# Four column blocks of 256 for the last gate, all behind the second MLP, its sum, product, add and squares by piece, and the spatial mixer by halves

### What is the reference?

```python
def adaln(c, w_ada, b_ada):
    mod = jax.nn.silu(c) @ w_ada + b_ada
    mod = mod.reshape(c.shape[0], N_MOD, D_MODEL)[:, :, None, :]
    return [mod[:, i] for i in range(N_MOD)]

def odd_mixer(h, w_in, g_v, b_v, w_s, b_s, w_out):
    ...
    z = h @ w_in
    u, v = z[..., :D_C], z[..., D_C:]
    v = layernorm(v, g_v, b_v)
    ...
    s = jnp.einsum('hts,bnshd->bnthd', ws, vc) + b_s[:, :L].T[None, None, :, :, None]
    y = u * s.reshape(B, T, D_C)
    return y @ w_out, v

def trunk(...):
    for l in range(DEPTH):
        sh1, sc1, gt1, sh2, sc2, gt2 = adaln(c, w_ada[l], b_ada[l])
        h = rmsnorm(x, g_mix[l]) * (1 + sc1) + sh1
        ...
        x = x + gt1 * out
        h = rmsnorm(x, g_ffn[l]) * (1 + sc2) + sh2
        f = jnp.square(jax.nn.relu(h @ w_ffn1[l])) @ w_ffn2[l]
        x = x + gt2 * f
    return rmsnorm(x, g_final), ...
```

### What was edited?

All four blocks of the last gate now stand behind the second MLP, so the block that stood between SC2 and that MLP is gone from there; the number of blocks stays 134. Each block holds 256 columns of the gate over all 1024 rows of the weight. The last one comes as two transfers of 128 columns. The gate is made in five pieces (256, 256, 256, 128 and 128 columns): for each one TensorE makes the row sums (32 matmuls of 64 or 32 columns), VectorE adds the bias, TensorE spreads the rows, VectorE multiplies and adds to `x`, and ScalarE squares. In the odd layer the statistics of `v` are taken after two of the four blocks of `in_u`, `v`, the spatial matmuls and the products with `u` go by halves of 512 columns, two instead of three blocks of SH2 stand ahead of the transposes of `y`, and the last block of SC2 is multiplied behind the transposes of the normalised `x`. ScalarE splits the first block of the last MLP after both halves of `h` instead of between them.

```diff
-LATE = 3
+LATE = 4
 FF = 4 * D
...
             *ada(1, SC1), *gate1[:2], *four("in_v")[:2], *gate1[2:], *four("in_v")[2:], *four("in_u"), *ada(1, SH2),
-            *four("out_c"), *ada(1, SC2), *ada(1, GT2)[:1], *ffn_order(1), *late]
+            *four("out_c"), *ada(1, SC2), *ffn_order(1), *late]
...
              (("yt", 0), "T0"), (("yt", 1), "T1"), ("out_c", "Y"),
...
+LATE_PIECES = ((0, 256), (256, 256), (512, 256), (768, 128), (896, 128))
...
         u_ready, v_ready, y_ready = sem("u_ready"), sem("v_ready"), sem("y_ready")
...
-                def rows(n, k, half, src, width, first=False):
-                    for grp in range(GROUPS):
-                        at_ = src + grp * width
-                        mm = nc.tensor.matmul(out[32 * grp:32 * grp + 32, half, 0:P], cT[:, k, :],
-                                              raw[:, n % RING, at_:at_ + P], start=first, stop=(k == KT - 1),
-                                              skip_group_check=True)
-                    return mm
-                def spread(half):
-                    pe.wait_ge(late_rows, half + 1)
+                def rows(i, n, at_):
+                    width = LATE_PIECES[i][1] // GROUPS
+                    if i >= 2:
+                        pe.wait_ge(late_rows, i - 1)
+                    for k in range(KT):
+                        for grp in range(GROUPS):
+                            src = at_ + (k * GROUPS + grp) * width
+                            mm = nc.tensor.matmul(out[32 * grp:32 * grp + 32, i % 2, 0:width], cT[:, k, :],
+                                                  raw[:, n % RING, src:src + width], start=(k == 0), stop=(k == KT - 1),
+                                                  skip_group_check=True)
+                    mm.then_inc(late_full, 1)
+                def spread(i):
+                    lo, width = LATE_PIECES[i][0] // GROUPS, LATE_PIECES[i][1] // GROUPS
+                    pe.wait_ge(late_rows, i + 1)
                     for grp in range(GROUPS):
                         part = slice(32 * grp, 32 * grp + 32)
-                        mm = nc.tensor.matmul(late_gates[:, grp, half * P:(half + 1) * P], sel[part, :],
-                                              gate_rows[part, 1, half * P:(half + 1) * P], start=True, stop=True,
-                                              skip_group_check=True)
+                        mm = nc.tensor.matmul(late_gates[:, grp, lo:lo + width], sel[part, :], gate_rows[part, 1, lo:lo + width],
+                                              start=True, stop=True, skip_group_check=True)
                     mm.then_inc(late_gate, 1)
-                n = BLOCK_OF[("late", 0)]
-                raw_landed(pe, n)
-                for kk in range(2):
-                    for half in range(2):
-                        mm = rows(n, 2 + kk, half, kk * D + half * P, GW, kk == 0)
-                mm.then_inc(block_used, 1)
-                n = BLOCK_OF[("late", 1)]
-                raw_landed(pe, n)
-                for kk in range(4):
-                    mm = rows(n, 4 + kk, 0, kk * BANK, P)
-                mm.then_inc(late_full, 1)
-                n = BLOCK_OF[("late", 2)]
-                raw_landed(pe, n)
-                for kk in range(2):
-                    rows(n, 4 + kk, 1, kk * BANK, P)
-                spread(0)
+                for c in range(LATE):
+                    n = BLOCK_OF[("late", c)]
+                    raw_landed(pe, n)
+                    rows(c, n, 0)
+                    spread(c)
                 pe.wait_ge(late_second, 16)
-                for kk in range(2, 4):
-                    mm = rows(n, 4 + kk, 1, kk * BANK, P)
-                mm.then_inc(late_full, 1)
-                spread(1)
+                rows(LATE, n, D)
+                spread(LATE)
...
             pe.wait_ge(ws_masked, 1)
-            pe.wait_ge(v_ready, 1)
             for i in range(HEADS):
+                if i % 4 == 0:
+                    pe.wait_ge(v_ready, i // 4 + 1)
                 mm = nc.tensor.matmul(out[:, i // 4, i % 4 * P:(i % 4 + 1) * P], ws_t[:, i, :], v[:, i * P:(i + 1) * P],
                                       start=True, stop=True, skip_group_check=True)
+                if i == 3:
+                    mm.then_inc(spatial_half, 1)
             give("spatial", mm)
             gate(1, GT1, 2)
-            ada(1, SH2, 0, 3)
-            pe.wait_ge(y_ready, 1)
+            ada(1, SH2, 0, 2)
             for b in range(2):
+                pe.wait_ge(y_ready, b + 1)
                 transposes(("yt", b), [u[:, k * P:(k + 1) * P] for k in range(4 * b, 4 * b + 4)], P)
-            ada(1, SH2, 3, 4)
-            piece_ready(("yt", 1))
-            projection("out_c", (h_hi, h_lo))
-            ada(1, SC2)
-            ada(1, GT2, 0, 1)
+            ada(1, SH2, 2, 4)
+            piece_ready(("yt", 0))
+            projection("out_c", (h_hi, h_lo), lambda: piece_ready(("yt", 1)))
+            ada(1, SC2, 0, 3)
             norm_transposes(N_FFN1, xn)
+            ada(1, SC2, 3, 4)
             ffn(1, N_FFN1)
...
             four_hi("in_v")
-            four_hi("in_u")
+            four_hi("in_u", 0, 3)
             std(N_V)
+            four_hi("in_u", 3, 4)
             full(act, "in_u")
...
             norm_pieces_hi(N_FFN1, 0)
-            half_hi(("ffn1", 1, 0, 0), 0)
             norm_pieces_hi(N_FFN1, 1)
-            half_hi(("ffn1", 1, 0, 0), 1)
-            ffn_hi(1, 1, AHEAD)
+            ffn_hi(1, 0, AHEAD)
             ffn(1)
...
-            squares, with_eps = [stat[:, N_FINAL, i:i + 1] for i in (14, 17)], stat[:, N_FINAL, 18:19]
-            for b in range(2):
-                act.wait_ge(x_added, 2 * len(GATED) - 1 + b)
-                cols = slice(b * BANK, (b + 1) * BANK)
-                own.step(sc.activation(xn[:, cols], x[:, cols], ACT.Square, scale=D ** -0.5, accum_out=squares[b]))
-                own.after()
-                if b == 0:
-                    own.step(sc.activation(with_eps, squares[0], ACT.Identity, bias=eps[:, :]))
+            last = len(LATE_PIECES) - 1
+            squares = [stat[:, N_FINAL, i:i + 1] for i in range(last + 1)]
+            so_far = [eps[:, :], *[stat[:, N_FINAL, 6 + i:7 + i] for i in range(last)]]
+            for i, (lo, width) in enumerate(LATE_PIECES):
+                act.wait_ge(x_added, 2 * len(GATED) - 1 + i)
+                cols = slice(lo, lo + width)
+                own.step(sc.activation(xn[:, cols], x[:, cols], ACT.Square, scale=D ** -0.5, accum_out=squares[i]))
+                own.after()
+                if i < last:
+                    own.step(sc.activation(so_far[i + 1], squares[i], ACT.Identity, bias=so_far[i]))
             own.after()
-            sc.activation(stat[:, N_FINAL, 15:16], squares[1], ACT.Sqrt, bias=with_eps).then_inc(added_ready, 1)
+            sc.activation(stat[:, N_FINAL, 15:16], squares[last], ACT.Sqrt, bias=so_far[last]).then_inc(added_ready, 1)
             act.wait_ge(rstd_ready, 1)
...
-                def rows(half):
-                    cols = slice(half * P, (half + 1) * P)
-                    dve.wait_ge(late_full, half + 1)
-                    dv.tensor_tensor(gate_rows[:, 1, cols], at("late")[:, half, 0:P], gate_rows[:, 1, cols], ALU.add)\
+                def rows(i):
+                    lo, width = LATE_PIECES[i][0] // GROUPS, LATE_PIECES[i][1] // GROUPS
+                    cols = slice(lo, lo + width)
+                    dve.wait_ge(late_full, i + 1)
+                    dv.tensor_tensor(gate_rows[:, 1, cols], at("late")[:, i % 2, 0:width], gate_bias[:, 3, cols], ALU.add)\
                       .then_inc(late_rows, 1)
-                def product(half, cols):
-                    dve.wait_ge(sum_copied, half + 1)
-                    dve.wait_ge(late_gate, half + 1)
-                    own.step(dv.tensor_tensor(xn[:, cols].rearrange("p (g n) -> p g n", g=GROUPS),
-                                              late_gates[:, :, half * P:(half + 1) * P],
-                                              xn[:, cols].rearrange("p (g n) -> p g n", g=GROUPS), ALU.mult))
+                def product(i):
+                    lo, width = LATE_PIECES[i]
+                    dst = xn[:, lo:lo + width].rearrange("p (g n) -> p g n", g=GROUPS)
+                    dve.wait_ge(sum_copied, lo // BANK + 1)
+                    dve.wait_ge(late_gate, i + 1)
+                    own.step(dv.tensor_tensor(dst, late_gates[:, :, lo // GROUPS:(lo + width) // GROUPS], dst, ALU.mult))
                     own.after()
                 rows(0)
-                product(0, FIRST)
-                rows(1)
-                add(FIRST)
-                product(1, SECOND_BANK)
-                add(SECOND_BANK)
+                for i, (lo, width) in enumerate(LATE_PIECES):
+                    product(i)
+                    if i + 1 < len(LATE_PIECES):
+                        rows(i + 1)
+                    add(slice(lo, lo + width))
...
```

(70 more changed lines are left out.)

### What does the profiler show before the change?

The page is one execution under the profiler, slowest core; times in us unless marked ns, Lnnn a source line. Parts: engine busy times, 40 slices in busy tenths (PEclk is TensorE's granted clock), DMA queues, the critical chain, the costliest instruction groups (busy, mean ns, idle before and its releaser), DMA issues.

```text
span 440.2 us, 7309 instructions; the slowest of 8 cores (437.2 to 440.2 us)
## 1 busy us (share of the span) xinstructions
PE 366.5 (83%) x2321; PEld 269.0 (61%) x2321; DVE 297.4 (68%) x413; ACT 243.1 (55%) x300; POOL 36.9 (8%) x94
## 2 busy tenths in 40 slices
PE   1454999987766999989999997857958999999992
PEld 0132679855435778867776464644736878878781
DVE  1327678774526888787885546754777789899764
ACT  1104572673306697786783336415335897888842
POOL 8630007500000000000000000000000000000000
PEclk9985999999966999999999679968886999999996
DMA  7999999999999999999999999999999999999981
GB/s 226 328 339 331 346 345 339 350 299 322 340 339 342 341 345 342 346 337 336 319 351 337 351 343 342 343 341 334 341 332 333 348 339 339 342 342 337 336 280 49
DMA packets 20879, 143.86 MB, mean 327 GB/s; under 512 B 2481, under 2 KB 2737, under 8 KB 3817
## 3 DMA queue, kind: packets, MB, share of 16 engines
q1 hardware_dynamic: 20426, 142.75, 95.7%
q0 software_dynamic: 272, 0.38, 0.2%
q10 hardware_dynamic: 144, 0.26, 0.2%
HBM read 142.48 MB, written 0.90 MB: 326 GB/s over the span
## 4 chain that ended last, share of the span: by engine, by line
DMA 56%; PE 29%; DVE 7%; issue 3%; ACT 2%; SPq 1%; DVEq 0%; ACTq 0%
DMA raw<-in_stream 56%; PE psum L615 24%; DVE w_lo L1037 2%; PE psum L538 1%; SPq L387 1%; PE psum L788 1%; PE psum L513 1%; ACT w_hi L818 1%; PE psum L630 1%; PE psum L552 1%; DVE h_lo L1131 0%; PE psum L567 0%; DVE x L1147 0%; DVE h L1124 0%; DVE h L1247 0%
## 5 line engine op out<-in xcount | busy, mean ns | idle before, releaser
L1037 DVE TENSOR_TENSOR w_lo<-raw,w_hi 128x1024 fp32r<-128x1024 f32 x172 | 203.0, 1221 | 57.8 <-ACT w_hi L818 52.1
L818 ACT ACTIVATE w_hi<-raw 128x1024 fp32r<-128x1024 f32 x172 | 175.6, 1054 | 94.7 <-DMA raw<-in_stream 61.2
L615 PE MATMUL psum<-w_hi,h_hi 128*128 128x512 f32 x248 | 103.8, 418 | 31.3 <-DVE w_lo L1037 31.0
L615 PE MATMUL psum<-w_lo,h_hi 128*128 128x512 f32 x248 | 100.7, 406 | 0.0
L615 PE MATMUL psum<-w_hi,h_lo 128*128 128x512 f32 x248 | 100.3, 404 | 0.0
L615 PEld LDWEIGHTS psum<-w_hi,h_hi 128*128 128x128 f32 x248 | 49.2, 198 | 51.1 <-issue 41.2
L538 PE MATMUL psum<-raw,cT 128*32 128x256 f32 x720 | 53.0, 439 | 25.0 <-DMA raw<-in_stream 25.0
L615 PEld LDWEIGHTS psum<-w_hi,h_lo 128*128 128x128 f32 x248 | 48.9, 197 | 11.0
L615 PEld LDWEIGHTS psum<-w_lo,h_hi 128*128 128x128 f32 x248 | 49.2, 198 | 9.5
L538 PEld LDWEIGHTS psum<-raw,cT 128*32 128x32 f32 x720 | 23.7, 122 | 51.1 <-issue 42.1
L615 PE MATMUL psum<-w_hi,ft_hi 128*128 128x512 f32 x96 | 38.6, 402 | 3.4 <-DVE w_lo L1037 3.3
(11 more groups left out here) (138 smaller groups left out, 275.1 us busy)
## 6 DMA issues: line engine op xcount, KB each, us to landing
raw<-in_stream SPq DMA_DIRECT2D x133, 1024.0 KB, 9.3
raw<-in_stream SPq DMA_DIRECT2D x2, 512.0 KB, 8.4
x<-in_x SPq DMA_DIRECT2D x1, 512.0 KB, 7.6
ws_t<-in_ws_t SPq DMA_DIRECT2D x1, 512.0 KB, 26.3
w_pool<-in_w_pool SPq DMA_DIRECT2D x1, 256.0 KB, 23.6
out_y<-xn SPq DMA_DIRECT2D x1, 256.0 KB, 2.4
out_y<-xn ACTq DMA_DIRECT2D x1, 256.0 KB, 2.7
slot<-in_slot SPq DMA_DIRECT2D x1, 197.0 KB, 33.9
```

Of the source, the lines that this page charges most:

```text
L615: mm = nc.tensor.matmul(out[:, b, :], act[a][:, k0 + kk, :], w[c][:, piece * BANK:(piece + 1) * BANK], start=(first and kk == 0 and i == 0 ...
L818: sc.activation(w_hi[:, (2 * s + half) % HALVES, :], raw[:, n % RING, half * D:(half + 1) * D], ACT.Copy)\
L1037: dv.tensor_tensor(w_lo[:, buf, :], raw[:, n % RING, half * D:(half + 1) * D], w_hi[:, buf, :].bitcast(F32), ALU.subtract).then_inc(lo_rea ...
```

### What were the times without the change?

| what | value |
|---|---|
| median of 3 executions | 441.58 us (441.3 to 441.62) |
| profiled execution, its own time | 441.72 us |
| its span, slowest core (core 4) | 440.2 us (cores: 437.2 to 440.2) |
| busy: TensorE, VectorE, ScalarE | 366.5 us (83%), 297.4 us (68%), 243.1 us (55%) |
| DMA | 143.86 MB, mean 327 GB/s |
| chain that ended last | DMA 56%, TensorE 29%, VectorE 7%, issue 3%, ScalarE 2% |
| last 11 us of the span (430 to 441) | TensorE busy 1.92 us, VectorE 4.85 us, ScalarE 2.75 us, granted clock 0.65 |
| granted clock, 340 to 430 us | 1.00 in each stretch of 10 us |
| DMA share, 390 to 420 us; 420 to 430 us | 0.99 to 1.01; 0.72 |
| wait of TensorE in 331 to 428 us | 7.1 us in two waits, the longest 6.6 us, on `w_lo` |

### Did it help?

New time over old: 1.0101, so slower.

The median went from 441.58 to 446.15 us (445.62 to 446.62). The ratio of the times is 1.0101, with a 95% interval of 1.0086 to 1.0116: slower by 1%. The profiled execution has a span of 445.1 us on its slowest core (core 5), where the kernel before had 440.2 us (core 4).

The account below looks back on a forecast made before the run. The prediction took TensorE, not a transfer, to bound the end: 6.5 us for the longer tail, less 2 for the earlier MLP and 1.2 for narrower last steps, gave +3.3 us; leaning lower, 444.2 us, range 440.8 to 447.0.

Parts of the forecast that it names:

- The bound of the tail: At the kernel's end: TensorE, not a transfer, sets the tail; DMA ends near 428 us, as the gate's products begin.
- The earlier end of the MLP: Last MLP: starts and ends about 2 us earlier, near 426 us, through the mixer by halves.
- the steps given: Mixer before the MLP: spatial matmuls 3.5 us earlier, out_c 4 us earlier, then 2 to 2.5 us lost behind out_c.
- The last product, add and square: End of the gate's tail: these shrink from 512 to 128 columns, saving about 1.2 us.
- The longer tail: Last gate: more row-sum records and five spreads instead of two add 5 to 9.4 us, middle 6.5.
- its own sum: Whole kernel: 6.5 - 2 - 1.2 = +3.3 us, before leaning a little lower.
- a clock kept up in the mixer: Mixer: less idle time may keep TensorE's clock up, so the forecast leans a little lower, to 444.2 us.
- the new sums: Last gate: 320 narrow records instead of 96 take 4.2 to 8.6 us instead of 2.5, at 13 to 27 ns each.
- three more handovers and spreads: Last gate's pieces: bias add and spread cost about 1.1 us a piece, so three more cost 3.3 us.
- The rival: Whole kernel: 13 ns records, MLP ending 4.5 us earlier and clock kept up give 440.9 us; faster by over 0.2%, chance 0.2.

### Why was the prediction right?

The main cause of the loss is the form of the gate's tail. The change makes the last gate in five column pieces behind the second MLP, where the kernel before made it in two halves. With only that form taken back, and everything else of the change kept, the kernel took 442.57 us against 441.39 for the kernel before, a ratio of 1.0019 (1.0007 to 1.0030) instead of 1.0101: 0.8 points of the 1.0 that were lost. The prediction said 444.2 us in a range of 440.8 to 447.0, slower; measured was 446.15 us. The direction and its reason held; the sizes came together partly by luck, as said below.

**The bound of the tail.** The prediction said that TensorE, and not a transfer, sets the end. That held for the changed kernel: in its trace from 331 us on TensorE has no wait for the stream. It held only because the tail had become long. With the tail in halves again, core 0 waited three times for the stream, 2.3 us in all.

**The earlier end of the MLP, forecast at 2 us.** The median of the cores moved from 425.7 to 423.7 us, by 2.0, but not by the steps given. The spatial matmuls start 2.8 us earlier in the median (3.5 were forecast) and the product with `out_c` 4.9 us earlier (4 were forecast). Of this 3.7 us are gone again at the start of the MLP, which comes only 1.2 us earlier, at 328.4 us instead of 329.6. The other 0.8 us were gained inside the MLP, where ScalarE waited for weight blocks 2.3 to 11.1 us on seven cores of the kernel before and at most 1.0 us on any core of the changed one. That the two errors cancel is luck. With the mixer changed and one gate block left ahead of the MLP, the kernel ran at 0.9991 (0.9981 to 1.0000) of the time before, and ScalarE waited 10.2 to 17.0 us for weight blocks during the MLP. With the gate block moved and the mixer as before, the MLP started at 331.3 us, 3 us later than with both on the same chip. It takes both: the compute chain must start earlier, and the blocks must come a block earlier.

**The last product, add and square, forecast at -1.2 us.** From the end of the last spread to the issue of the last store it was 4.19 us and is 3.07 us: -1.12.

**The longer tail, forecast at +6.5 us (5 to 9.4).** This term was too small by 2.1 us: between the first sums and the last spread the slowest core took 13.59 us instead of 4.96, +8.63. Its numbers were not all read rightly: 80 records in 2.39 us are 29.9 ns each, and 27 ns is only what further records of the kind add (112 took 3.26 us in the run with the tail in halves), the sums before were 3.03 us with the last 16 records and not 2.5, and the middle of 5 to 9.4 is 7.2. The forecast also leaned 0.7 us lower than its own sum, for a clock kept up in the mixer. These 2.1 and 0.7 us, less the 0.6 us by which the MLP's end moved further on the slowest core than forecast, are about the 2 us by which the time lay above the forecast. By its parts, the new sums took 6.54 us, within the 4.2 to 8.6 forecast, and a stop that the sum did not have took 1.71 us. The 3.4 us that are left are three more handovers and spreads, where 3.3 were forecast. Two things were not foreseen:

- The supply of instructions. At full clock 64 records with 64 columns did take only 1.10 us. But TensorE stopped in the middle of the second piece for 1.25 to 2.41 us, at the same record on all cores, with a packet of 16 KB of instructions 1.9 to 2.9 us ahead of the end of every stop. Where the next sums were put ahead of each spread, the kernel ran no faster (ratio 1.0100), the stop stood at the same count of records and grew to 2.00 to 3.47 us. With half the records left out, six cores had no stop and two had 0.38 and 0.42 us at nearly the same count, and the ratio fell to 1.0007. That the stops are the load of instructions is inferred from their place, their distance of some 250 instructions and the packets; no view names it. By the Trainium skill, "Runtime: NRT & Kernel Launch", section "Instruction fetch mechanics", the engine's instruction memory is refilled in blocks of 16 KiB, 256 instructions. The distance and the packets agree. The same section calls the cost of crossing a block "mostly hidden". If the stops are that crossing, it is up to 2.41 us in the open here, and the measurement decides.
- The clock. The prediction leaned lower, since less idle time in the mixer might keep the clock up, and did not ask what the waits in the tail do to it. In the mixer the clock was kept up in 290 to 300 us (granted 0.96 to 1.00 on all cores, 0.50 to 0.83 before), but in 320 to 330 us, where TensorE now waited 9 us for the MLP's first blocks, it was 0.50 to 0.74 (0.55 to 0.89 before). In the tail the granted clock of the slowest core was 1.00 up to the end of the stop, 0.79 in 430 to 431 us, and 0.50, the lower of the two levels (1.2 GHz), from there on. Sums of 64 columns then took 1.94 us instead of 1.10, and a spread 0.70 instead of 0.45. In the kernel before the last spread still ran at the full clock, in 0.50 us. Core 3 of the changed kernel, which kept the full clock in 429 to 433 us, had the shortest stretch of all, 12.3 us.

**The rival.** The way to a faster kernel was cheap narrow records, an MLP 4.5 us earlier and a clock kept up. The records at full clock were nearly as cheap as that, but the MLP came 2 us earlier and the clock fell. Even with the clock kept up the tail alone would have cost more than was gained: with the mixer as before, one core ran the five pieces at the full clock and without a stop, in 9.17 us. That is 4.2 us more than 4.96, against 2.0 and 1.1 us gained.

How the 8.6 us divide can be estimated with that core, although it is of another run: about 4.2 us are the work and the handovers of more and narrower pieces, and about 4.4 us the stop and the lower clock together. So even the least that was forecast, 5 us, is more than the pieces cost by themselves. That 6.5 us was still too low is the work of the stop and the lower clock. The stop is 1.7 us on the slowest core. The lower clock is 0.84 us for the third sums, about 0.25 us for each of the two 64-column spreads behind the stop, 0.32 us for each of the last two sums (1.08 us instead of 0.76) and 0.23 us for each of their spreads (0.65 instead of 0.42), 2.4 us in all. Whether the stop brought the clock down is not shown: with half of the sums left out, a core without a stop and without a wait for the stream fell to 0.50 as well.

### What carries over to other kernels?

Before a tail is cut into finer pieces, look at what the last transfer leaves open: here it ended before TensorE was through with its work, so a finer last piece waited for nothing that came sooner, and each piece added its own sums, handover and spread. Count instructions as well as columns: here TensorE ran some 120 records of about 15 ns, each with a weight load, and then stood still, and taking out the waits ahead of that place only lengthened the stop. A stage that is made earlier gains only what the transfers behind it allow, so look for the stream's last landing before pricing a gain, on all cores and not on the slowest alone.

### What did the runs show of the hardware?

- In a run of narrow matmuls TensorE stopped for 1.25 to 2.41 us, with no releaser but "issue", at the same record on all cores; with the waits ahead of it taken out it was 2.00 to 3.47 us, at the same count of records. It came back about 250 instructions later on the two cores whose clock stayed up longer. With the sums halved it was at most 0.42 us, on two cores. In another kernel with the same pieces one core had none, where the packet of instructions stood some 3 us ahead of that place.
- Halving the columns of a narrow record saved less than half. At full clock 64 records of 64 columns took 1.10 us and 64 of 32 columns 0.76; at the half clock they took 1.94 and 1.08 us. So in the changed kernel each of the two last pieces, of 128 columns, cost TensorE as much in sums (1.08 us) as a piece of 256 at the full clock.
- Records of 128 columns ran without such a stop: 112 of them in 3.26 us at the full clock, on the one core that did not wait for the stream.
- Two chips gave the unchanged kernel 444.10 and 441.39 us, more than most differences studied here.
